# First two experts: both gathers ahead of the first product, in two banks

## What was changed

The first half gather goes into bank 2 (`FIRST_LEAD`) and the second half into bank 0, one right behind the other, both ahead of the first gate product. The transposes of the combine weights move in front of both gathers and write another bank (`OB[1]`). The dummy matmuls behind the transposes and in front of the first gather are taken away (2 and 3), and 3 are added to the 8 that stand behind the router. Later experts keep their order.

```diff
+        FIRST_LEAD = banks[2]
...
                 dve.wait_ge(gathered, i + 2)
-                nc.vector.tensor_tensor(dst, banks[0][:, :].rearrange("p (k s) -> p k s", s=2 * C),
+                bank = FIRST_LEAD if isinstance(i, int) and i < 0 else banks[0]
+                nc.vector.tensor_tensor(dst, bank[:, :].rearrange("p (k s) -> p k s", s=2 * C),
                                         col(gain_m[:, c:c + 4], 2 * C), ALU.mult).then_inc(ex_made, 1)
...
             dve.wait_ge(comb_turned, 1)
-            nc.vector.tensor_copy(combT, bank45[0:E, 1, T:2 * T].rearrange("p (t q) -> p t q", t=NT)).then_inc(combT_made, 1)
+            nc.vector.tensor_copy(combT, OB[1][0:E, 0:T].rearrange("p (t q) -> p t q", t=NT)).then_inc(combT_made, 1)
...
-            keep_warm(8)
+            keep_warm(11)
...
-            def gather(n, half, newest):
+            def gather(n, half, newest, bank=banks[0]):
...
-                        last = mm(banks[0][:, P * k:P * k + P], xn[:, t, c:c + P], hot[:, t, :, :].rearrange("p u s -> p (u s)"),
+                        last = mm(bank[:, P * k:P * k + P], xn[:, t, c:c + P], hot[:, t, :, :].rearrange("p u s -> p (u s)"),
                                   start=(t == 0), stop=(t == NT - 1))
...
-                if u % 2 == 0:
+                if u % 2 == 0 and not first:
                     gather(None, 1, False)
-                elif not (in_last and u == STEPS - 1):
+                elif u % 2 and not (in_last and u == STEPS - 1):
                     gather(it + 3, 0, True)
...
             pe.wait_ge(xn_ready, 1)
-            keep_warm(3)
-            gather(2, 0, True)
             pe.wait_ge(comb_made, 1)
             for t in range(NT):
-                last = nc.tensor.transpose(bank45[0:E, 1, T + P * t:T + P * t + P], comb[:, t, :], ident[:, :])
+                last = nc.tensor.transpose(OB[1][0:E, P * t:P * t + P], comb[:, t, :], ident[:, :])
             last.then_inc(comb_turned, 1)
+            gather(2, 0, True, FIRST_LEAD)
+            gather(None, 1, False)
             pe.wait_ge(bias_made, 2)
-            keep_warm(2)
             expert(0, 0, True)
```

## The program it belongs to

```python
def moe_ffn(h, w_router, b_router, w_e_gate, b_e_gate, w_e_up, b_e_up, w_e_down, b_e_down):
    xt = h.reshape(B * T, D)                                   # 256 x 1024
    logits = (xt @ w_router + b_router).astype(jnp.float32)    # 32 experts
    top_val, top_idx = lax.top_k(logits, TOP_K)                # 4 of 32
    top_w = jax.nn.softmax(top_val, axis=-1)
    combine = jnp.sum(jax.nn.one_hot(top_idx, N_EXPERTS) * top_w[..., None], axis=1)

    def expert_step(acc, args):
        wg, bg, wu, bu, wd, bd, cw = args                      # each w is 1024 x 1024, float32
        g = jnp.minimum(xt @ wg + bg, SWIGLU_LIMIT)
        u = jnp.clip(xt @ wu + bu, -SWIGLU_LIMIT, SWIGLU_LIMIT)
        y = ((u + 1.0) * g * jax.nn.sigmoid(SWIGLU_ALPHA * g)) @ wd + bd
        return acc + cw[:, None].astype(y.dtype) * y, None

x = x + moe_ffn(rms_norm(x, g_mlp), ...)
```

## Where the time went without the edit

| | |
|---|---|
| median of 3 runs | 1153.81 us (1153.73 to 1155.06) |
| profiled execution | 1151.62 us, span 1149.9 us |
| TensorE matmul busy | 1094.7 us, 95% of the span |
| VectorE busy | 412.8 us, 36% |
| DMA | 438.88 MB, mean 382 GB/s, 427 to 429 GB/s in most slices of the expert part |
| chain that ended last | PE 57%, DMA 37%, DVE 3% |
| gathers (L1725) | 512 matmul records, 62.5 us |

### One profiled run, no edit

How to read it: one execution, slowest core, us unless ns; L and a number is a source line. 1 busy time by engine, 2 the same in 40 slices (tenths; PEclk the granted TensorE clock), 3 DMA queues, 4 the chain that set the end, 5 groups by cost and what they waited for, 6 DMA issues and landing times.

```text
span 1149.9 us, 14617 instructions
## 1 busy us (share of the span) xinstructions
PE 1094.7 (95%) x5758; PEld 517.2 (45%) x5758; DVE 412.8 (36%) x940; ACT 172.8 (15%) x364; POOL 117.8 (10%) x106
## 2 busy tenths in 40 slices
PE   7999999999999999999999999999999999999998
PEld 6878889844334333333333333333333333333323
DVE  5773667732323322222222222222222222222223
ACT  5454664400000000000000000000000000000000
POOL 5555446100000000000000000000000000000000
PEclk9999999999999999999999999999999999999999
DMA  7964820999999999999999999999999999999996
GB/s 269 339 208 165 273 98 23 409 369 429 427 427 427 427 427 428 429 429 429 428 429 429 429 429 429 429 429 429 429 428 429 429 429 428 428 429 427 428 427 267
DMA packets 49516, 438.88 MB, mean 382 GB/s; under 512 B 6626, under 2 KB 12838, under 8 KB 24646
## 3 DMA queue, kind: packets, MB, share of 16 engines
q1 hardware_dynamic: 49430, 438.23, 92.0%
q10 hardware_dynamic: 48, 0.13, 0.0%
HBM read 437.30 MB, written 1.05 MB: 381 GB/s over the span
## 4 chain that ended last, share of the span: by engine, by line
PE 57%; DMA 37%; DVE 3%; ACT 1%; POOL 1%; issue 1%; SPq 0%; DVEq 0%; ACTq 0%
PE bank L1747 33%; DMA ring<-in_w_e_up_dram 21%; DMA ring<-in_w_e_gate_dram 15%; PE bank L1725 3%; PE bank L1766 2%; PE bank L1741 2%; PE bank L1538 1%; PE bank L1539 1%; PE bank L1540 1%; DVE w_lo L387 1%; PE bank L1786 1%; DMA ring<-in_w_in_dram 1%; PE bank L1584 1%; PE bank L1655 1%; PE bank L1657 1%; PE bank L1656 1%
## 5 line engine op out<-in xcount | busy, mean ns | idle before, releaser
L1747 PE MATMUL bank<-ring,heads 128*64 128x512 f32 x3008 | 677.0, 597 | 18.9 <-DMA ring<-in_w_e_gate_dram 16.7
L1747 PEld LDWEIGHTS bank<-ring,heads 128*64 128x64 f32 x3008 | 204.0, 136 | 425.1 <-issue 377.5
L1281 DVE TENSOR_SCALAR heads<-bank 128x512 f32<-128x512 f32 x32 | 22.1, 692 | 304.4 <-PE bank L1747 304.4
L1333 DVE TENSOR_TENSOR x<-x,bank 128x512 f32<-128x512 f32 x124 | 79.9, 684 | 133.6 <-PE bank L1766 133.6
L387 POOL TENSOR_TENSOR w_lo<-ring,w_hi 128x512 fp32r<-128x512 f32 (+2 forms) x54 | 95.1, 1783 | 56.7 <-ACT w_hi L660 56.3
L821 ACT ACTIVATE work<-bank 128x256 f32<-128x256 f32 x32 | 12.3, 383 | 498.2 <-PE bank L1779 498.2
L1766 PE MATMUL bank<-heads,work 64*128 64x512 f32 x248 | 72.2, 641 | 0.0
L1725 PE MATMUL bank<-work,xn 128*128 128x128 f32 x512 | 62.5, 275 | 0.0
L1725 PEld LDWEIGHTS bank<-work,xn 128*128 128x128 f32 x512 | 59.7, 192 | 0.8 <-issue 0.8
L660 ACT ACTIVATE w_hi<-ring 128x512 fp32r<-128x512 f32 (+2 forms) x84 | 57.7, 728 | 15.7 <-PE bank L1407 7.9
L1309 DVE COPY heads<-bank 128x512 f32<-128x512 f32 x31 | 21.4, 692 | 85.1 <-PE bank L1786 85.1
(11 more groups left out here) (306 smaller groups left out, 951.3 us busy)
## 6 DMA issues: line engine op xcount, KB each, us to landing
ring<-in_w_e_up_dram SPq DMA_DIRECT2D x63, 2048.0 KB, 33.6
ring<-in_w_e_down_dram SPq DMA_DIRECT2D x63, 2048.0 KB, 32.6
ring<-in_w_e_gate_dram SPq DMA_DIRECT2D x62, 2048.0 KB, 32.0
ring<-in_w_in_dram SPq DMA_DIRECT2D x8, 2048.0 KB, 8.9
spare<-in_w_e_gate_dram SPq DMA_DIRECT2D x2, 2048.0 KB, 15.9
ring<-in_w_out_dram SPq DMA_DIRECT2D x2, 2048.0 KB, 7.8
ring<-in_w_in_dram SPq DMA_DIRECT2D x2, 1024.0 KB, 8.4
ring<-in_w_ck_dram SPq DMA_DIRECT2D x1, 2048.0 KB, 13.5
```

Source lines behind the costliest of these rows:

```text
L1281: nc.vector.tensor_scalar(e_g, banks[1][:, :], LIMIT, None, ALU.min).then_inc(g_made, 1)
L1333: ins = nc.vector.tensor_tensor(x[:, t, 512 * h:512 * h + 512], x[:, t, 512 * h:512 * h + 512], bank67[:, j % 2, :], ALU.add)
L1747: last = mm(bank[C * half:C * half + C, :], lhs(kk), w[:, k, 512 * half:512 * half + 512], start=(kk == 0 and m == "down"), stop=(kk == KD ...
```

## A guess before measuring

The prediction took DMA, the stream of weight loads, as the bound. TensorE's gain was eaten by the later first issue, leaving about 0.6 us from later loads queued sooner: from 1153.81 to 1153.2 us, range 1151.9 to 1154.8.

## On the chip

New time over old: 0.9982, so close to no change.

In 20 runs of each, the changed kernel took 1152.55 us in the median (1150.47 to 1154.52) against 1154.91 us (1151.17 to 1159.13) of the kernel before: a ratio of 0.9982, 95% interval 0.9974 to 0.9991. Timed again beside the experiments it took 1152.30 us (12 runs) against 1153.72 us (35 runs), a ratio of 0.9990, 0.9980 to 0.9999. The medians differ by 2.4 us in the first set and by 1.4 us in the second; the two intervals together reach from 0.1 to 3.0 us.

What follows compares the result with a forecast made beforehand.

Steps and rivals of the forecast that it cites:

- DMA bounds and TensorE's gain is only worth what the stream makes of it: Expert part: DMA share 1.01 at 428 GB/s between 600 and 700 us; only moving the weight-load stream moves the end.
- the wait of 0.85 us: TensorE's wait for VectorE between the first two gate halves, which the change was to remove along with a 1.95 us gather.
- the second gather in front delays the first load: First gate half behind both gathers: about 1.0 us later; with the dummies, first load issued about 1.6 us later, at 242.2.
- from 236.4 to 237.5 us: Ahead of the first gate half: VectorE's read ends at 236.4 before; the second gather would end at 237.5 after.
- before the change the second load went out only when the first had landed: At the hole in the kernel before: second load issued at 247.1 once the first landed, ending at 254.0.
- what is left of the hole: Hole at about 240 us: second load ends at 254.0 before and after; about 0.6 us of gain remains.
- loads queued sooner: Behind the hole: later loads enter the queue sooner, worth about 0.6 us.
- 2 us of start: Estimated start time of a load at the hole, added to about 4.9 us of streaming per load.
- the three added dummies: Behind the router, ahead of the count on which everything hangs: cost 0.4 to 1.3 us, say 0.7.

## Looking back

### Why the prediction was right, and what it sized too small

The hole is the stretch, at about 240 us, in which the ring of weight buffers is full and the stream of loads runs dry. The first and the second load are the two that go out first behind it: the first waits for the first gate half of the first expert, the second for the second gate half. F is the issue of the last load ahead of the hole. A trace is called at full clock where the granted clock of TensorE stayed at 1.00 (2.4 GHz) in this stretch; in the profile before and in the first profile of the changed kernel it fell to 0.50 (1.2 GHz) on the dummies.

**The main cause.** The kernel is bound by its stream of weight loads, and the change closes one of two gaps in a hole of that stream. A load streams in about 4.9 us. Before, the second load was issued 6.5 us behind the first, because a gather and a wait for VectorE stood between the two gate halves, and the stream lost 2.3 us between the two loads. With both gathers in front, the second gate half follows the first at once, the second load is issued 3.4 us behind the first, and that gap is gone (0.1 us or less). The price is a first load that goes out later, which made the gap ahead of it 0.4 us longer at full clock and 1.2 us longer in the first profile of the changed kernel. This is shown from two sides. With that second load alone held back by one more wait, and TensorE's order left as changed, the two issues lay 7.5 us apart, the kernel took 1154.71 instead of 1152.30 us, and the stream in the 20 us around the hole fell from 386 to 331 GB/s, which is 2.6 us of it. With the second gather alone put back between the gate halves it took 1153.67 us, as much as the kernel before (1153.72 us).

**That DMA bounds and TensorE's gain is only worth what the stream makes of it** was right. TensorE is busy through the whole stage after the change, with the gather and the wait of 0.85 us gone from between the halves, and holding back one load takes away everything that this had brought. Every traced run, of whichever kernel, ended 10.0 us behind the landing of its last load.

**That the second gather in front delays the first load** was right in kind. In the first profile of the changed kernel the first load was issued 1.3 us later (forecast 1.6) and the second 1.75 us sooner (forecast 1.3). The gather in front, forecast to cost the first load 1.0 us, cost 0.63 us: at full clock the first load went out at F + 15.76 with both gathers in front and at F + 15.13 with one between the halves. This is why the 3.1 us by which the ends of the two gate halves moved together (from 6.5 to 3.4 us) shrink to a gain of 1.4 to 2.4 us in the medians. (The terms of the forecast were added loosely: 1.0 and 0.7 us make 1.7 and not 1.6, and from 236.4 to 237.5 us it is 1.1 and not 1.0.)

**That before the change the second load went out only when the first had landed** was wrong. It went out 6.49 us behind the first, and the first landed 8.7 us behind its own issue, so both were under way for 2.2 us. What opened the gap is that 6.5 us is more than the 4.9 us in which one load streams.

**The term that was mis-sized is what is left of the hole.** The prediction let the second load end at the same time with and without the change, and gave 0.6 us for loads queued sooner without working it out. The same end came about: the second load landed at F + 30.6 before and at F + 30.5 after. (In five of six traces the first load landed 8.4 to 8.7 us behind its issue, in the sixth 9.9. That is 3.5 us or more beyond the 4.9 us of streaming, where the sum took 2 us of start, but it enters both sides alike.) By bytes the stream lost 3.9 us in the hole before and 2.85 us after, a gain of 1.1 us; between two profiles at full clock, with the gather between the halves and in front, 3.5 and 2.0 us, a gain of 1.5 us. In the first profile of the changed kernel all loads from the third behind the hole to the seventh landed 0.6 us sooner, which is the forecast's figure. But a load counts as landed only when the slowest of 16 DMA engines is done. By the 16 completion records of the third load, the mean engine finished it 1.0 us sooner (34.9 us behind F before, 33.9 us after), and at full clock 1.6 us sooner than with the gather between the halves (34.5 and 33.0 us). The Trainium skill, page "DMA: Bandwidth & Descriptors", section "Why a DMA increments its semaphore by 16 and not by 1", says that up to 16 engines finish a transfer independently and only the full count means that the data has landed. In the trace before, the 16 completion writes of one load lie 1.6 to 4.5 us apart, which agrees.

**The other mis-sized term is the three added dummies**, matmuls whose result nobody reads, put at 0.7 us in every run. They cost that in the one trace of the 11 dummies in which the clock fell on them: VectorE waited 1.09 us for the count instead of 0.41, which is 0.68 us. In three of four traces with 11 dummies the granted clock stayed at 1.00, the dummies took 2.70 instead of 4.33 us, and TensorE waited 0.32 or 0.33 us for VectorE behind them, so that there they cost nothing. I had read the 0.50 of one trace as a property of the kernel.

**What was luck.** The forecast of 1153.2 us lies 0.65 us from the 1152.55 us measured, but only because it was counted from a median of three runs, 1153.81 us; over 20 runs the kernel before took 1154.91 us. As a gain, the forecast of 0.6 us is a quarter of the 2.4 us of the first set and under half of the 1.4 us of the second. The ratio of 0.9982 is still within the 0.2% that was given a chance of 0.81, but its interval reaches to 0.26%.

**What stays open.** The two sets of timed runs put the gain at 2.4 us and at 1.4 us in the medians, and the bytes in the hole explain 1.1 to 1.5 us. Whether the first set holds more than this and chance was not settled. In the profiled pair the end of the stream came 1.8 us sooner, counted from F. By last landings 0.6 us of that was there at the third load behind the hole, and the other 1.2 us came where single loads took 6.0 us to land instead of 4.9 (see the last section): two of them before and one after. By bytes, 1.1 us of it was there behind the hole. What the three added dummies are worth was not settled either: with eight instead of 11, everything else as changed, the kernel took 1152.78 us against 1152.30.

### What to carry to other kernels

- Where loads wait for buffers to come free and the stream has a hole, compare the distance between two releases with the time in which one load streams (here 4.9 us). With the two releases 3.4 us apart the stream lost 0.2 us or less between the loads, with 6.5 us apart 1.9 to 2.3 us, with 7.5 us apart 2.6 us. Work that can stand ahead of both releases belongs there even though it delays the first, as long as it costs the first less than it closes between the two (here 0.4 against 1.9 us at full clock).
- Price a hole by the bytes that the stream misses in a window that holds all of it, not by the last landing.
- A change of the clock that one profile shows in a short stretch may be missing in the next profile of the same kernel. Take two before it becomes a term of a sum.

### What the hardware did that was not expected

**The clock fell in one profile and not in the next of the same kernel.** The changed kernel had a granted clock of 0.50 from about 229.2 to 232.6 us in its first profile and 1.00 throughout that stretch in the second, with TensorE busy before it in both. The 22 records of the dummies took 4.33 and 2.70 us, and the loads behind them were issued 1.04 us apart, counted from the last load before them. The Trainium skill, page "TensorE: Matmul & The Clock Gate", section "What's actually happening", says that the number of matmuls that run at the low clock at the start of a kernel differs from run to run of one kernel; here the two traces show such a difference in the middle of it.

**Where a load landed late, a packet of instructions had run.** The page of the changed kernel lists, beside the weight loads, packets of instructions, 25 in one queue (queue, packets, MB, share of 16 engines):

```profile
q1 hardware_dynamic: 49430, 438.23, 92.0%
q8 instruction: 25, 0.41, 0.1%
```

By the packet records, one of these (16 KB) took 1.1 us in the middle of the stream, where a weight packet of the same size took 0.61 us. In the busy stream a load lands every 4.9 us. In the trace before, two intervals were 6.0 and 6.1 us long, with landings at 286.5 and 1071.3 us, and after the change one was 6.0 us, with a landing at 369.8 us; in each of the three an instruction packet ran. In all six traces together there are seven such intervals behind the hole (5.6 to 6.3 us), each with one of these packets in it. But the queue had 11 or 12 such packets in every trace between 250 and 1125 us, and most left no long interval. For the interval that ended at 286.5 us, the view of the DMA queues of the kernel before, from 281 to 286.5 us, holds the packet:

```profile
q1 hardware_dynamic: 157, 2.31, 99.0%
q8 instruction: 1, 0.02, 1.2%
```

The loads behind such an interval landed every 4.9 us again and so did not make up the 1.1 us. A reading that fits, but was not tried in a run, is that one of the 16 DMA engines falls behind by the time of the packet, and that it shows only where this engine becomes the last of the 16. The time of the kernel would then depend on which engines the packets hit, in steps of 1.1 us between runs of one kernel. Against even steps stands the second trace of the changed kernel: it has no such interval, and its landings fell 1.2 us behind over some 40 loads in two smaller steps.
